# Silu of the g projection from exp and ln with VectorE's product, reordered start loads, late modulation slabs spread anew

## The edit

Three things. In the g stage ScalarE no longer computes Silu: it computes exp(-g), ln(1 + .) and exp(-.) into a new tile `sig`, one after the other, and VectorE multiplies `sig` with g, read from PSUM, as its first work of each step. At the start the unit matrix is issued ahead of the first slab, and six small loads ahead of the first two x tiles. The modulation slabs 8 to 15 and 19 stand behind other jobs: two behind each g job, none behind an output projection.

```diff
-    behind = {("halo", 0): 16, ("halo", 1): 17, ("halo", 2): 18, ("g", 0): 19, ("g", 1): 12, ("conv", 0): 13, ("conv", 2): 14, ("conv", 4): 15,
-              ("conv", 6): 8, ("outproj", 0): 9, ("outproj", 1): 10, ("outproj", 2): 11}
+    behind = {("halo", 0): [16], ("halo", 1): [17], ("halo", 2): [18], ("g", 0): [19, 12], ("g", 1): [13, 14], ("conv", 0): [15],
+              ("conv", 2): [8], ("conv", 3): [9], ("conv", 5): [10], ("conv", 6): [11]}
...
-        if (kind, n) in behind:
-            mod(behind[kind, n])
+        for m in behind.get((kind, n), []):
+            mod(m)
...
+    sig = palloc("sig", [128, 512], F32, 81920 + 7 * 2048)
...
# ScalarE, a group of g
-                            copy((kind, n, at), sg_sb[:, at, n * 512:(n + 1) * 512], B.of(kind, n, at)[:], func=AF.Silu)
+                            act.wait_ge(P.sem, P.at(kind, n, at))
+                            if (n, at) != (0, 0):
+                                act.wait_ge(V.sem, V.at("sg", n * NT + at - 1))
+                            act.activation(out=sig[:], in_=B.of(kind, n, at)[:], func=AF.Exp, scale=-1.0).then_inc(A.sem, A.tick())
+                            act.wait_ge(A.sem, A.n)
+                            act.activation(out=sig[:], in_=sig[:], func=AF.Ln, bias=1.0).then_inc(A.sem, A.tick())
+                            act.wait_ge(A.sem, A.n)
+                            act.activation(out=sig[:], in_=sig[:], func=AF.Exp, scale=-1.0).then_inc(A.sem, A.tick("sig", n * NT + at))
...
# VectorE, a group of g
+                            dve.wait_ge(A.sem, A.at("sig", n * NT + at))
+                            dve.tensor_tensor(out=sg_sb[:, at, n * 512:(n + 1) * 512], in0=B.of(kind, n, at)[:], in1=sig[:], op=ALU.mult).then_inc(V.sem, V.tick("sg", n * NT + at))
+                            B.give(V, kind, n, at)
...
# GpSimd's queue
+            pool.dma_start(out=identb[:], in_=consts_d[:, 0, :]).then_inc(ident_in, 16)
             load(0)
-            pool.dma_start(out=identb[:], in_=consts_d[:, 0, :]).then_inc(ident_in, 16)
...
# SyncE's queue
-            for x in range(2):
-                load_xt(x)
             for dst, src in ((pick[:], pick_d), (bmT[:].rearrange("p n j -> p (n j)"), bmodT), (flags[:], flags_d), (mask[:], mask_d), (sel[:], sel_d),
                              (glagb[:], glag_d.partition_broadcast(128))):
                 sp.dma_start(out=dst, in_=src).then_inc(small2, 16)
+            for x in range(2):
+                load_xt(x)
```

## The program it belongs to

```python
mx = silu(c) @ w_mod + b_mod                 # 6 vectors: sh1, sc1, gt1, sh2, sc2, gt2 (24 slabs of 512 columns)
hx = modulate(rmsnorm(x, norm1_g), sh1, sc1)
q, k, v, g, lf, lb, cb, cc, cx = split_proj(hx @ w_in)
o  = gla_bidir(q, k, v, log_sigmoid(lf @ w_gate_f + b_gate_f) / 16, ...)      # scans in both directions
o  = rmsnorm_per_head(o) * gla_norm_g * silu(g)
y  = cb * conv_grid(cc * cx, conv_w)
x1 = x + gt1 * (concat([o, y]) @ w_out)
h2 = modulate(rmsnorm(x1, norm2_g), sh2, sc2)
x2 = x1 + gt2 * ((silu(h2 @ w_ffn_gate) * (h2 @ w_ffn_up)) @ w_ffn_down)
out = rmsnorm(x2, final_g)
```

## Baseline

| what | before |
|---|---|
| time, median of 3 (lowest to highest) | 1772.63 us (1768.4 to 2038.32) |
| profiled execution, its time and span | 1772.3 us, span 1770.8 us |
| busy in the span: PE, DVE, ACT, POOL | 1624.8, 494.0, 379.2, 276.6 us |
| chain that ended last: PE, DMA, DVE, ACT | 81%, 9%, 4%, 3% |
| us 0 to 103 (x tiles, first slabs): PE busy, DMA share | 26.64 us, 0.84 |
| us 405 to 502 (g stage): PE, DVE, ACT busy, DMA share | 86.06, 54.09, 83.96 us, 0.44 |
| us 502 to 670 (conv stage): PE busy, DMA share | 165.57 us, 0.66 |
| us 670 to 820 (output projection): PE busy, DMA share | 140.59 us, 0.85 |

### One profiled run, no edit

How to read it: one execution, slowest core, us unless ns; L and a number is a source line. 1 busy time by engine, 2 the same in 40 slices (tenths; PEclk the granted TensorE clock), 3 DMA queues, 4 the chain that set the end, 5 groups by cost and what they waited for, 6 DMA issues and landing times.

```text
span 1770.8 us, 21714 instructions; the slowest of 8 cores (1756.5 to 1770.8 us)
## 1 busy us (share of the span) xinstructions
PE 1624.8 (92%) x8242; PEld 770.6 (44%) x8242; DVE 494.0 (28%) x862; ACT 379.2 (21%) x710; POOL 276.6 (16%) x251
## 2 busy tenths in 40 slices
PE   1468889998899997998999999999999999999996
PEld 1334344454554543444444444444444444444442
DVE  1312223215565452225211121100221111220047
ACT  1411143329943320114110000011001000000124
POOL 1000000000000000343000053000252000450036
PEclk8579899999999998999999999999999999999998
DMA  9799892574385669776578345343254442354423
GB/s 165 188 166 161 159 223 51 96 125 82 68 148 95 121 120 252 148 125 142 109 125 158 67 77 107 54 89 69 43 98 84 89 82 38 72 97 94 84 73 154
DMA packets 51145, 199.09 MB, mean 112 GB/s; under 512 B 3436, under 2 KB 3812, under 8 KB 47588
## 3 DMA queue, kind: packets, MB, share of 16 engines
q0 software_dynamic: 43568, 159.59, 51.0%
q1 hardware_dynamic: 7476, 38.12, 6.2%
HBM read 348.10 MB, written 8.39 MB: 201 GB/s over the span
## 4 chain that ended last, share of the span: by engine, by line
PE 81%; DMA 9%; DVE 4%; ACT 3%; issue 2%; POOL 0%; DVEq 0%; POOLq 0%; SPq 0%; ACTq 0%
PE psf L416 54%; PE psf L780 14%; DMA xt<-xs 5%; PE psf L423 4%; PE psf L769 3%; DMA slab<-w_in 2%; DMA slab<-w_out 2%; PE psf L746 2%; ACT junkbc L795 1%; PE psf L463 1%; DVE xn L1067 1%; PE psf L473 1%; DVE kf L1214 1%; PE psf L529 0%; ACT L868 0%
## 5 line engine op out<-in xcount | busy, mean ns | idle before, releaser
L416 PE MATMUL psf<-h2T,slab 128*128 128x512 bf16 x2688 | 582.0, 379 | 0.0
L416 PEld LDWEIGHTS psf<-h2T,slab 128*128 128x128 bf16 x2688 | 262.7, 98 | 319.2 <-issue 4.0
L1504 POOL TENSOR_TENSOR xres<-xres,etmp 128x512 f32<-128x512 f32 x160 | 213.1, 1337 | 257.2 <-DVE etmp L1315 250.6
L1053 ACT ACTIVATE sgate<-psf 128x512 bf16<-128x512 f32 x88 | 52.5, 597 | 779.6 <-PE psf L416 761.2
L1315 DVE TENSOR_TENSOR etmp<-psf,bc 128x512 f32<-128x512 f32 x160 | 110.0, 690 | 279.5 <-PE psf L780 174.0
L780 PE MATMUL psf<-slab,hT_lo 128*128 128x512 bf16 x768 | 181.4, 379 | 0.0
L416 PE MATMUL psf<-hxT,slab 128*128 128x512 bf16 x768 | 172.6, 382 | 0.0
L1476 DVE TENSOR_TENSOR hT_lo<-psf,sgate 128x512 bf16<-128x512 f32 x64 | 44.2, 691 | 335.6 <-PE psf L416 335.6
L780 PEld LDWEIGHTS psf<-slab,hT_lo 128*128 128x128 bf16 x768 | 75.2, 98 | 90.6
L416 PEld LDWEIGHTS psf<-hxT,slab 128*128 128x128 bf16 x768 | 74.8, 99 | 87.6 <-issue 4.9
L780 PE MATMUL psf<-slab,hT_hi 128*128 128x512 bf16 x384 | 98.5, 379 | 0.0
(11 more groups left out here) (202 smaller groups left out, 1292.2 us busy)
## 6 DMA issues: line engine op xcount, KB each, us to landing
slab<-w_mod POOLq DMA_DIRECT2D x24, 2048.0 KB, 21.4
slab<-w_ffn_gate POOLq DMA_DIRECT2D x11, 2048.0 KB, 13.8
slab<-w_ffn_up POOLq DMA_DIRECT2D x11, 2048.0 KB, 13.5
slab<-w_in POOLq DMA_DIRECT2D x9, 2048.0 KB, 21.1
slab<-w_ffn_down POOLq DMA_DIRECT2D x12, 1536.0 KB, 10.5
xt<-xs SPq DMA_DIRECT2D x16, 1024.0 KB, 8.2
slab<-w_conv POOLq DMA_DIRECT2D x8, 1536.0 KB, 13.7
xres<-xs SPq DMA_DIRECT2D x8, 1024.0 KB, 15.6
```

The lines of the kernel that those rows point to most:

```text
L416: ins = pe.matmul(ps, lhsT=lhs(k), rhs=rhs(k), start=(k == 0), stop=(k == KC - 1))
L1053: act.activation(out=sgate[:, c, half * 512:(half + 1) * 512], in_=B.of(kind, n, j)[:], func=AF.Silu).then_inc(A.sem, A.tick(kind, n, j))
L1504: pool.tensor_tensor(out=x, in0=x, in1=etmp[added[0] % 2][:], op=ALU.add).then_inc(G.sem, G.tick("res", added[0]))
```

## Measured

The edit cost 1.6% of the run time.

The changed kernel took 1801.16 us (1798.7 to 1905.53) against 1772.63 before: ratio 1.0157, 95% interval [1.0108, 1.0206], 28.5 us slower. The forecast was 1780, with a range to 1796. Runs in a slower state of the chip, such as the one of 1905.53 us, are left out of the ratios.

The account below looks back on a forecast made before the run. TensorE was taken to set the time through its waits for kf and for weight slabs, with x tiles pacing the start. Terms -5 + 9 + 6 + 4 - 9 = +5 us, plus some landing contention, gave 1780 us, range 1765 to 1796.

Parts of the forecast that it names:

- the sum: Whole kernel: -5 + 9 + 6 + 4 - 9 = +5 us, and with some contention in the landings 1780 us.
- the waits before g 1 and conv 0: g stage to conv 0: TensorE waits some 9 us for g 1's slab and some 6 us for conv 0's.
- the credit for the output projection: Output projection: its second slab is asked for one job earlier, so its wait of 9.2 us goes.
- The pairs in the conv stage: Behind conv 3 and conv 6: two slabs asked for together, 24.3 us of transfer under 22 us work, about 2 us each.
- The new Silu: g stage: dropping both table loads saves 0.3 us a step, 5 us over 16 steps.
- the reason that was forecast: g stage: VectorE's product stands first, behind all three passes, old products after it, so kf gains far less than ScalarE.
- The order at the start: Start of the kernel: taken as neutral, the same bytes in another order, with the x tiles setting the pace.

## Looking back

### Why the prediction was wrong

The direction was right and the size was not: forecast 7 us slower, measured 28.5 us slower (ratio 1.0157 [1.0108, 1.0206]). The main cause is the new order of the modulation slabs. Put alone into the kernel before, it cost 28.6 us (ratio 1.0164 [1.0148, 1.018]); with it undone and all the rest of the change kept, the kernel took 1769.19 us against 1769.78 (0.9992 [0.9982, 1.0003]). Two steps of the sum failed by size: on the slowest core the waits before g 1 and conv 0 were 24.3 us where 15 were taken, and the five groups at low clock behind its three waits took 9.2 us more than at full clock, for which the sum had nothing. A third step, the credit for the output projection, had its mechanism wrong.

- **The waits before g 1 and conv 0: mechanism right, size too small.** Three places rotate. With two modulations behind g 0, g 1 is the third job after it, so its slab can be asked for only when g 0's last group is done; behind g 1 the same holds for conv 0. Forecast were waits of 9 and 6 us; on the slowest core they were 13.6 and 10.7. Two mistakes added up: TensorE had 3.0 us of work left where 4.5 were reckoned, and the slabs landed in 16.3 and 13.5 us where 13.8 and 10.5 were taken, medians of loads in the FFN. With the two added modulations working on their neighbours' slabs, all their arithmetic kept but no place taken, g 1's slab was asked for as g 0 began, some 45 us earlier, both waits went, and the kernel took 1771.5 us (1.0009 [0.9999, 1.002]): the place is the cause, not the work.
- **The clock behind the waits: left out of the sum.** The windows of the profiled core show a granted clock of 0.70 and then 0.52, averages over stretches between the levels of 1.2 and 2.4 GHz, in the 15 us behind the wait for g 1, after 13.6 us without work. The first groups behind its three waits took 5.81, 5.85 and 5.57 us and the second groups behind two of them 4.85 and 5.23, where one takes 3.63 at full clock. On the other cores only the first of g 1's and of conv 0's groups was slow, by 1.0 to 2.6 us. Matmuls of no use (fillers), put into the two waits, held the first group of g 1 at 3.61 us, so its loss comes from the idle time. The second group's does not come from the idle time alone: with fillers g 1's took 3.86 and 4.61 us on two cores, and with the old slab order, and no wait for a slab, 4.12 on one; what slows it stays open. The Trainium skill, TensorE: Matmul & The Clock Gate, under "Loop structure matters more than you think", says that a matmul behind a long wait for a DMA runs cold; the traces agree for the first group (on one core 5.52 us without fillers, 3.61 with them).
- **The 9 us credited to the output projection: wrong job.** Here the mechanism itself failed. The forecast took the 9.2 us wait for a w_out slab as that of the second slab, which the new order asks for earlier. It is the first slab's: before, the trace shows its load issued at 670.71 us, at the end of conv 6, and the first output group starting at 701.90 behind the wait. The new order does not ask for it earlier. On three of the four cores with the shorter spans in the changed kernel that wait is 7.2 to 8.2 us, where the four shorter ones before had 3.5 to 4.0. On the four longer ones, which had 7.9 to 9.2 before, it is replaced by a wait of 5.8 to 7.4 us for conv 7's slab; that delay lets the w_out slab land in time (on core 6 asked for at 707.09 us, landed 29.9 us later, first output group at 738.60). So the wait did leave the slowest core, but by luck. The output projections also got 7.9 us shorter; in the traces three modulations have moved out of them and their first groups run at full clock (0.99 granted in the stage, 0.97 before). The g and conv stages took the modulations in.
- **The pairs in the conv stage: half right.** Twice a modulation slab and a conv slab are asked for together, and 2 us of wait were forecast for each pair, from 24.3 us of transfer under 22 us of work. The first conv slab, conv 4's, landed 23.7 us after its request on the slowest core, and no core waited for it. The second, conv 7's, landed after 29.3 us, beside six x tiles for the residual that were asked for 16 us into it; the longer cores waited 5.8 to 7.4 us.
- **The new Silu: right, off by little.** Forecast 5 us; with the old slab order the g stage was 3.5 us shorter. The eight groups of g 0 went from 47.1 to 45.5 us, the stretches behind g 0 and g 1 from 3.6 and 3.7 to 2.6 us each, and g 1's groups stayed at 48. The wait for kf went from 10.5 us in 14 steps to 5.0 in 6. That dropping 2.56 us of table loads a step gains so little fits the reason that was forecast: VectorE's product waits for all three passes (1.56 us in one step) ahead of the products that make kf. No run took the product out of that place, so this is not shown. In the whole time the 3.5 us are not resolved. The Trainium skill, ScalarE: Activation LUTs, under "Table sets: the hidden batching unit", says that ln and exp have a set in common; the trace agrees, as exp, ln and exp stand behind each other with no load between them (0.60, 0.63, 0.63 us).
- **The order at the start: right.** On the slowest core after and before, the first x tile landed at 39.5 us instead of 17.3, but the last of the first eight was asked for at 75 and 74 us, and the first matmuls of q began at 102.6 us as against 102.7. On the eight cores g 0 began at 379 to 391 us after and at 380 to 390 before.

Why one core of two neighbours lands its slabs some 3 us later was not tried.

### What to carry to other kernels

With a ring of n places, n - 1 short jobs in a row behind a long one take the prefetch away: the job after them is the n-th, and its load can be asked for only when the long one ends. Count jobs between the one that frees a place and the one that takes it whenever the order of a list changes, and price the wait with the landing on the slowest core, plus the groups at low clock behind it. And before a wait is credited to a change, find by start times which job it belongs to: here the row summed over the stretch named a w_out slab, and only the timeline told that it was the first of four.

### What the runs showed of the hardware

One core of each pair of neighbours (0 and 1, 2 and 3, and so on) is longer than the other: 1770.8 and 1756.7 us for cores 0 and 1 before, 1799.6 and 1772.9 for cores 6 and 7 after, and which of the two it is changes from run to run (cores 0 and 1 took 1779.2 and 1791.5 after). Asked for ahead of two modulation slabs, g 1's slab landed in 16.3 us on core 6 and in 13.1 on core 7, so their waits were 13.6 and 10.3 us. As the metric is the slowest core, every wait for a load counts at the slower one's price. The Trainium skill, HBM Reference, under "Specifications (TRN2)", says that the two cores of a domain share its bandwidth; the landing times fit that, but no run here loaded with one core of a pair alone.

The low clock outlasts a wait by different times: with waits of 13.6 and 13.7 us, the second group of g 1 took 4.85 us on core 6 of the changed kernel and 3.63 us on core 1. Filler matmuls through the wait did not hold the clock behind it: on core 1 it was 1.00 in the wait and 0.90 and 0.87 in the 15 us that followed.
